# TensorE's order in the expert rounds: both halves of up first, then the next gather, transposes, give-back, down

**Profiler page.** One profiled execution on the slowest core, in us unless ns is written; L12 is line 12 of the kernel. 1 busy time (PEld: TensorE's weight loads), 2 busy tenths in 40 slices (PEclk: granted clock), 3 DMA queues, 4 the chain that ended last, 5 costly groups with the idle time before them and its releaser, 6 DMA issues. The chain is left out here.

```text
span 1689.6 us, 20545 instructions
## 1 busy us (share of the span) xinstructions
PE 1518.0 (90%) x7641; PEld 897.8 (53%) x7641; DVE 810.3 (48%) x1514; ACT 371.9 (22%) x706; POOL 211.4 (13%) x311
## 2 busy tenths in 40 slices
PE   4999978789899998888998989998898999999977
PEld 2777757378844533353443444443443466656663
DVE  2344547635465557843221143475745144575553
ACT  3222237111112100010000020001530235532230
POOL 0000005610000000001111100001520001213330
PEclk9899978856799999899999999999999999999988
DMA  9322001321097769489999973526022120121120
GB/s 349 121 68 82 1 1 32 104 73 33 2 351 248 275 248 344 138 337 407 404 362 414 403 273 122 175 99 199 1 75 80 51 102 18 50 100 50 52 75 25
DMA packets 130418, 267.96 MB, mean 159 GB/s; under 512 B 30056, under 2 KB 40584, under 8 KB 125707
## 3 DMA queue, kind: packets, MB, share of 16 engines
q1 hardware_dynamic: 120400, 224.71, 38.1%
q0 software_dynamic: 9920, 41.95, 6.3%
HBM read 312.78 MB, written 4.19 MB: 188 GB/s over the span
## 5 line engine op out<-in xcount | busy, mean ns | idle before, releaser
L2806 PE MATMUL ps<-hT,ring 128*128 128x512 f32 x256 | 111.8, 593 | 3.1 <-PEq L2713 2.7
L1410 PE MATMUL ps<-ring,hT 128*128 128x512 f32 x256 | 111.8, 593 | 1.9 <-PEq L191 1.8
L340 DVE SCALAR_TENSOR_TENSOR ada_acc<-ring,cact,ada_acc 128x512 f32<-128x512 f32 x154 | 104.1, 746 | 0.5
L645 PE MATMUL ps<-hT,ring 128*128 128x256 f32 x384 | 90.4, 390 | 5.3 <-PEq L191 5.3
L2441 PE MATMUL ps<-hT,ring 128*128 128x512 f32 x208 | 90.4, 592 | 0.0
L645 PEld LDWEIGHTS ps<-hT,ring 128*128 128x128 f32 x384 | 74.3, 196 | 19.4 <-issue 8.0
L2806 PEld LDWEIGHTS ps<-hT,ring 128*128 128x128 f32 x256 | 47.9, 190 | 60.9 <-issue 60.9
L1410 PEld LDWEIGHTS ps<-ring,hT 128*128 128x128 f32 x256 | 48.0, 190 | 60.3 <-issue 60.3
L2072 DVE TENSOR_TENSOR hid<-silu,ps 128x256 f32<-128x256 f32 x12 | 5.1, 421 | 144.1 <-ACT silu L2022 144.1
L2441 PEld LDWEIGHTS ps<-hT,ring 128*128 128x128 f32 x208 | 39.5, 190 | 48.5 <-issue 48.3
L736 DVE SCALAR_TENSOR_TENSOR conv<-xpad,taps,conv 128x512 f32<-128x512 f32 (+1 forms) x96 | 63.6, 663 | 3.4
(11 more groups left out here) (539 smaller groups left out, 2730.2 us busy)
## 6 DMA issues: line engine op xcount, KB each, us to landing
ring<-in_w_in SPq DMA_DIRECT2D x16, 2048.0 KB, 10.7
ring<-in_ada_w SPq DMA_DIRECT2D x12, 2048.0 KB, 10.0
ring<-in_w_ada SPq DMA_DIRECT2D x12, 2048.0 KB, 9.0
ring<-in_expert_w SPq DMA_DIRECT2D x44, 512.0 KB
ring<-in_expert_w POOLq DMA_DIRECT2D x44, 512.0 KB
far<-in_expert_w SPq DMA_DIRECT2D x44, 512.0 KB
far<-in_expert_w POOLq DMA_DIRECT2D x44, 512.0 KB
ring<-in_expert_w SPq DMA_DIRECT2D x22, 1024.0 KB
```

Of the source, the lines that this page charges most:

```text
L340: ins = dve.scalar_tensor_tensor(out=part, in0=slot[:, kt], scalar=c[:, kt:kt + 1], in1=part, op0=ALU.mult, op1=ALU.add)
L645: ins = pe.matmul(ps[:, j % BANKS, s * L:(s + 1) * L], slot[:, kt, (j % 4) * P:(j % 4 + 1) * P], (hTc, hTx)[s][:, kt], start=(kt == 0), st ...
L1410: ins = pe.matmul(ps[:, 2 + i % BANKS], hTx[:, kt, t * P:(t + 1) * P], stream.slot(n)[:, kt], start=(kt == 0), stop=(kt == KT - 1))
L2806: ins = pe.matmul(bank, slot[:, kt, j % 4 * P:(j % 4 + 1) * P], hT[:, kt], **edge)
```

**Old kernel.**

| what | before |
|---|---|
| time, median of 3 runs | 1697.21 us (1693.43 to 1699.76) |
| span of the profiled execution | 1689.6 us |
| TensorE busy, whole span | 1518.0 us (90%) |
| VectorE, ScalarE, GpSimd busy | 810.3, 371.9, 211.4 us |
| first up of the rounds, start | 745.65 us |
| expert weights issued by SyncE, first and last | 749.67 and 966.53 us |

**Computes.**

```python
TOP_K = 2; D_MODEL = 1024; D_EXPERT = 256; N_EXPERTS = 32      # float32
...
hid = jax.nn.silu(jnp.einsum('td,edf->tef', t, w1[sl])) * jnp.einsum('td,edf->tef', t, w3[sl])
out = out + jnp.einsum('tef,efd->td', hid * gate[:, gi, :, None], w2[sl])
```

**Modification.** The loop of TensorE over the rounds issues the same calls in another order. The second half of up follows the first at once; the gather of the next round, the transposes and both give-back products come after it, then down. The orders of the other engines are as they were.

```diff
                             gather(0)
                             for q in range(N):
                                 up(q, 0)
+                                up(q, 1)
                                 if q + 1 < N:
                                     gather(q + 1)
-                                up(q, 1)
+                                turn(q)
                                 if q:
                                     combine(q - 1, 0)
-                                turn(q)
-                                if q:
                                     combine(q - 1, 1)
                                 down(q)
```

**Estimate beforehand.** Expert-weight transfers were taken to set the pace, TensorE close beside. A gain of at most about 1.8 us against one lag of up to 3.8 us and a little DMA idleness was put at +3.5 us: 1701 us, range 1695 to 1709.

**Effect.** Run time went up by 0.61%.

The changed kernel took 1704.72 us (median of 16 runs, 1701.88 to 1710.79), the kernel before 1694.87 us beside it (16 runs): a ratio of 1.0061, 95% interval 1.0046 to 1.0075. It is slower by some 10 us. The time lies inside the forecast range, but the move is nearly three times the +3.5 us that was summed, and its median falls in the case, slower by over 0.5%, that was given a chance of 0.21.

What follows compares the result with a forecast made beforehand.

Steps and rivals of the forecast that it cites:

- forecast range: Whole kernel: 1695 to 1709 us, held 8 in 10 likely, around a predicted 1701 us.
- the +3.5 us that was summed: Whole kernel: net of a bounded gain in idle DMA time and a loss from lags, put at +3.5 us.
- slower by over 0.5%: Whole kernel: outcome given a chance of 0.21, against 0.74 for within 0.5% and 0.05 for faster by over 0.5%.
- the transfers set the pace: Expert rounds: weight transfers pace them, DMA share 1.02 in 765 to 785 us; TensorE busy 16.5 to 18.9 of each 20.
- no transfer would end earlier: Expert rounds: with a full queue, all three weight sets keep the same time between release and use.
- only 1.8 us of DMA time lay idle: Two thinnest later stretches of the expert rounds: idle DMA time of about 1.8 us bounds the gain.
- a wait without the gather as cover would make a round lag: Round at 766.63 us: second half of up starts no earlier, gather follows it; next round begins at 787.0 instead of 785.6.
- the term for the lags: Expert rounds: lags mostly absorbed; one lag stays at the stage's end, up to 3.8 us, plus a little DMA idleness.
- strongest way to the slower side: Light rounds: third set released so late that DMA engines run dry, 2.5 us in six of them, about 1712 us.
- transposes, copies and give-back would stay covered: Expert rounds: moving the gather leaves transposes, copies and give-back covered; no size given.

**Why the time lies in the range and the sum was a third of the loss.**

The main cause: with the gather moved behind the second half of up, nothing stands between the two halves of up while the second weight set is still on its way. TensorE waits there, up to 6.0 us, and only then does the second half, the gather, transposes, give-back and down, whose end releases the third weight set. The request for it comes late (in the first round that waits, 17.2 us after the start of the second half instead of 11.1), the DMA engines run dry (busy shares of 0.82 and 0.81 in two stretches of 20 us where they had 0.98 and 1.02), and since the transfers set the pace, the expert rounds take 257.7 us instead of 247.3. Several runs show it. With the gather alone moved the kernel is as slow as with the whole change (1.0063, 1.0042 to 1.0083). With other ready work, both give-back products of 3.7 us together, in the gather's old place, the loss is gone although the gather stays late (0.9998, 0.9975 to 1.0020). And with the weight transfers left out the two orders take the same time (1667.39 and 1669.56 us).

Point by point:

- That the transfers set the pace, at a busy share of the DMA engines of 1.02, which is taken as full, and TensorE's work runs close beside them, held: without transfers the rounds took 221.1 us instead of 247.3 in the old order. In the stretches with that share they moved 393 to 415 GB/s. The Trainium skill, in "DMA: Bandwidth & Descriptors", section "Where 436 GB/s comes from", puts the ceiling of the DMA fabric at 435 GB/s and says that transfers between HBM and SBUF are bound at about 358 GB/s per core. The traces agree with the first in that no 20 us stretch of the expert rounds shows more than 416 GB/s; they lie above the second, and here the measurement decides.
- That with full DMA engines no transfer would end earlier, and that little could be gained because only 1.8 us of DMA time lay idle, held: in the first round that waits the second set was asked for at 754.00 us instead of 756.93, and yet the second half of up could start only at 774.68 instead of 772.35. The earlier request did no harm: with it put back behind the gather in the changed kernel, the time was no shorter, 1714.29 us (1.0100, 1.0068 to 1.0132).
- That a wait without the gather as cover would make a round lag held in kind. After the first round that waits, the prediction had the next round begin 1.4 us later than before, at 787.0 us; it began at 791.6. Of these 4.6 us, 2.3 are the second half's later start (774.68 instead of 772.35; 1.0 us of it because all rounds of that trace start later), and the rest is the clock, which the prediction left out: the second half of up took 6.11 us after the wait, 2.5 us more than the 3.64 at full clock (0.3 us of it is won back by the shorter order). In the stretch from 765 to 785 us the mean granted clock is 0.74, a mixture of the two levels of 1.2 and 2.4 GHz.
- The step that failed is the size of the term for the lags: "Such lags are mostly absorbed ... what stays is one lag at the end of the stage, up to 3.8 us, and a little DMA idleness where the third set is released late". They were to be absorbed because the transfers behind them would still end when they did; but the late request for the third set made these start later too. The rounds grew by 10.4 us instead of 3.5, and what the DMA shares lack to a full 1.02 between 785 and 985 us rose from 1.8 to 11.6 us. The case that the prediction named as the strongest way to the slower side, DMA engines run dry because the third set is released late, is what happened, though mostly in two deep gaps (8.2 of the 11.6 us) rather than 2.5 us in each of six rounds, and at 1704.7 us rather than 1712. The range took it in because it reached up to 1709 us.
- That transposes, copies and give-back would stay covered held, and a little more: a round in which TensorE waits for nothing takes 17.9 us instead of 18.2, with and without transfers.

TensorE's own account closes in about the same sum. Its waits in up and down rose from 20.6 to 28.8 us (+8.2). The halves of up that ran partly at the lower clock cost 9.7 us over full speed after (6.11 + 5.34 + 5.29 + 6.03 + 5.11, against 5 x 3.63) and 3.4 us before (5.29 + 5.34): +6.3. Eleven rounds of 0.34 us less give back some 3.7. That makes +10.8 us, against 10.4 measured.

How much of the loss is the clock's alone stays open. Matmuls that nobody reads, put into three of the waits of the changed kernel, took 3.4 us off the slow halves and left the ratio at 1.0053 (1.0025 to 1.0081), which does not tell a small part from a third. Either way the extra cost of the clock came with the uncovered wait: with the give-back as cover it was 3.1 us (5.34 + 5.01, against 2 x 3.63), as in the kernel before.

**What to carry to other kernels.**

Where transfers into single buffers set the pace, independent work belongs directly ahead of the instruction that waits for the transfer; here the give-back products served there as well as the gather had. An order that is shorter on the engine by itself can lose if it moves that work behind the wait, because all that follows then releases its buffers later. Before such a move, look up for every buffer when it is released and how much work the DMA engines still have at that moment: a share of 1.0 says that they are full, not that they would stay so.

**What the runs showed of the hardware.**

TensorE's lower clock came after some waits of little more than 2 us, and its cost adds to the wait. In the kernel before and the changed one, a half of up (32 matmuls) took 3.64 us after waits of 1.87 to 1.93 us, but 5.1 to 5.3 us after 2.17, 2.20, 3.05, 3.10 and 3.96 us, 6.11 after 4.45 and 6.03 after 6.03 us. In two of these halves the granted clock of the changed kernel (the number ahead of the DMA share) was near 0.5, the level of 1.2 GHz:

```profile
775.00:780.00 5.00, 5.00 (x28) 1.25 (x24) 0.00 (x0) 0.00 (x0) 0.00 (x0) 0.53 1.01 405
...
900.00:905.00 5.00, 3.87 (x20) 1.13 (x24) 0.00 (x0) 0.00 (x0) 0.00 (x0) 0.50 1.01 414
```

The length of the wait alone does not decide it: with the gather alone moved a half took 3.64 us after a wait of 3.26 us, and with the second request put back behind the gather one took 3.64 us after a wait of 3.62 us. The Trainium skill, in "TensorE: Matmul & The Clock Gate", section "Part 1: The HAM clock gate (the "warmup" mystery)", names two states of this clock, 1.2 and 2.4 GHz, set by how busy the array has been; the longest single matmul of up in the trace of the changed kernel, 1061 ns against a median of 592 (1.8 times), agrees roughly with the lower one.
